# Expert stage of a one-core transformer block: VectorE forms the gated values ahead of the second down chunk's low part instead of behind it

### What is the reference?

```python
def hierarchical_moe(h, w_rg, b_rg, w_re, b_re, w_gate, w_up, w_down):
    ...
    def expert_step(acc, inp):
        wg, wu, wd, cw = inp
        hidden = jax.nn.silu(t @ wg) * (t @ wu)
        return acc + cw[:, None].astype(t.dtype) * (hidden @ wd), None

    out, _ = lax.scan(expert_step, jnp.zeros_like(t), (w_gate, w_up, w_down, combine.T))
    return out.reshape(B, S, D)
```

### What does the change do?

In every tile but the last, VectorE's `hid` goes from behind the low part at p 7 (the second down chunk) to ahead of it, with the waits that belong to it. The last tile had it there already. No operation is added or taken away, and the orders of the other engines stay.

```diff
                 order = LAST_ORDER if last else ORDER
                 for p in range(4, len(order)):
-                    if p == (7 if last else 8):
+                    if p == 7:
                         v.wait_ge(chunk_mm, CHUNKS * j + UP_DONE)
                         v.wait_ge(sil_up, j + 1)
                         if not first:
                             v.wait_ge(hT_mm, j)
                         V.tensor_tensor(hid[:], PS[:, 3, :], sil[:], ALU.mult).then_inc(hid_up, 1)
                     if p == 10:
                         hidden_lo(j)
                     lo_chunk(i, s, p, *order[p])
```

### What does the profiler show before the change?

The page is one execution under the profiler, slowest core; times in us unless marked ns, Lnnn a source line. Parts: engine busy times, 40 slices in busy tenths (PEclk is TensorE's granted clock), DMA queues, the critical chain, the costliest instruction groups (busy, mean ns, idle before and its releaser), DMA issues.

```text
span 1451.3 us, 18009 instructions
## 1 busy us (share of the span) xinstructions
PE 1231.4 (85%) x6132; PEld 971.4 (67%) x6132; DVE 885.3 (61%) x1201; ACT 696.6 (48%) x951; POOL 402.9 (28%) x358
## 2 busy tenths in 40 slices
PE   3799899997999766639997379999999999999990
PEld 2689788885677555534554367777777777777770
DVE  4588421113454477561112568889988888898873
ACT  5500312113545554330111167777777777777752
POOL 5400000002910043223323123233333333333323
PEclk9889999999999978779998599999999999999995
DMA  9746111210110003032111499989776454545417
GB/s 318 221 149 219 53 46 43 58 43 7 38 30 15 0 1 117 1 116 89 73 58 58 125 396 372 373 290 363 266 227 228 122 159 130 150 139 142 147 29 260
DMA packets 106268, 205.89 MB, mean 142 GB/s; under 512 B 4713, under 2 KB 48841, under 8 KB 106225
## 3 DMA queue, kind: packets, MB, share of 16 engines
q1 hardware_dynamic: 96066, 169.51, 33.2%
q0 software_dynamic: 9488, 33.20, 9.6%
q10 hardware_dynamic: 672, 2.62, 0.5%
HBM read 172.24 MB, written 29.93 MB: 139 GB/s over the span
## 4 chain that ended last, share of the span: by engine, by line
PE 59%; DVE 15%; issue 9%; DMA 9%; ACT 7%; POOL 1%; SPq 0%; DVEq 0%; ACTq 0%; POOLq 0%
PE PS L899 8%; PE PS L690 4%; PE PS L691 4%; PE PS L692 4%; DMA wg<-in_expert_w_gate 4%; PE PS L961 4%; DVE w_lo L1761 4%; PE PS L956 4%; PE PS L957 4%; PE PS L720 3%; PE PS L942 3%; PE PS L940 3%; PE PS L941 3%; PE PS L744 2%; ACT w_hi L1269 2%
## 5 line engine op out<-in xcount | busy, mean ns | idle before, releaser
L940 PE MATMUL PS<-w_hi,XT_hi 128*128 128x512 f32 x496 | 200.5, 404 | 7.6 <-DVE w_lo L1761 6.1
L942 PE MATMUL PS<-w_hi,XT_lo 128*128 128x512 f32 x496 | 194.9, 393 | 0.0
L941 PE MATMUL PS<-w_lo,XT_hi 128*128 128x512 f32 x496 | 194.8, 393 | 0.0
L2073 POOL TENSOR_TENSOR w_lo<-wu,w_hi 128x1024 fp32r<-128x1024 f32 x31 | 74.4, 2400 | 361.2 <-ACT w_hi L1269 361.2
L1269 ACT ACTIVATE w_hi<-wu 128x1024 fp32r<-128x1024 f32 x124 | 131.5, 1063 | 49.5 <-PE PS L961 41.1
L1761 DVE TENSOR_TENSOR w_lo<-wg,w_hi 128x1024 fp32r<-128x1024 f32 x124 | 146.2, 1221 | 10.0 <-ACT w_hi L1269 7.8
L1761 DVE TENSOR_TENSOR w_lo<-wd,w_hi 128x1024 fp32r<-128x1024 f32 x124 | 145.9, 1219 | 2.1 <-ACT w_hi L1269 2.1
L1269 ACT ACTIVATE w_hi<-wg 128x1024 fp32r<-128x1024 f32 x124 | 124.5, 1059 | 23.7 <-DMA wg<-in_expert_w_gate 22.9
L1269 ACT ACTIVATE w_hi<-wd 128x1024 fp32r<-128x1024 f32 x124 | 124.1, 1062 | 0.6
L1761 DVE TENSOR_TENSOR w_lo<-wu,w_hi 128x1024 fp32r<-128x1024 f32 x93 | 111.1, 1222 | 13.1 <-ACT w_hi L1269 9.4
L690 PE MATMUL PS<-hT_hi,w_t_hi 128*128 128x512 f32 x272 | 108.9, 400 | 4.1 <-DVE w_t_lo L1406 4.1
(11 more groups left out here) (332 smaller groups left out, 2468.9 us busy)
## 6 DMA issues: line engine op xcount, KB each, us to landing
wg<-in_expert_w_gate SPq DMA_DIRECT2D x16, 2048.0 KB, 14.3
wu<-in_expert_w_up SPq DMA_DIRECT2D x16, 2048.0 KB, 13.4
wd<-in_expert_w_down SPq DMA_DIRECT2D x16, 2048.0 KB, 13.8
ada<-in_w_ada SPq DMA_DIRECT2D x16, 1024.0 KB, 5.3
w_t<-in_w_in SPq DMA_DIRECT2D x17, 512.0 KB, 3.9
ada_first<-in_w_ada SPq DMA_DIRECT2D x8, 1024.0 KB, 9.8
X<-in_x SPq DMA_DIRECT2D x1, 4096.0 KB, 13.8
acc_rows<-X SPq DMA_DIRECT2D x8, 512.0 KB, 2.6
```

The source lines that it names most:

```text
L940: mm(o, XT_hi[s][:, k, :], hi, start=(k == 0), stop=False)
L941: mm(o, XT_hi[s][:, k, :], lo, start=False, stop=False)
L942: m = mm(o, XT_lo[s][:, k, :], hi, start=False, stop=(k == K - 1))
L2073: G_.tensor_tensor(w_lo[:, place(p)], weights(c, 1 - s if nxt else s), w_hi[:, place(p)].bitcast(F32), ALU.subtract).then_inc(lo_pool, 1)
```

### How long did it take before?

| | us |
|---|---|
| median of 3 runs | 1455.08 |
| lowest and highest | 1454.1 and 1455.35 |
| the profiled execution, its own time | 1453.07 |
| its span | 1451.3 |
| TensorE matmul busy in the span | 1231.4 (85%) |
| VectorE busy | 885.3 (61%) |
| ScalarE busy | 696.6 (48%) |
| GpSimd busy | 402.9 (28%) |

### What was predicted before the run?

The prediction took TensorE to bound the expert stage: 29 tiles times a 0.36 us bubble in VectorE's order add 10.4 us, from about 1455 to 1465 us. Its range was 1460.5 to 1468 us, 8 times in 10.

### What happened to the run time?

The kernel now needs 0.72% more time.

The changed kernel took 1465.26 us, the median of 6 runs (1460.91 to 1468.22), against 1454.95 us for the kernel before beside it. The ratio is 1.0072, with a 95% interval of 1.0052 to 1.0093: slower by 10.3 us. The profiled execution took 1462.91 us and its span is 1461.1 us.

The account below looks back on a forecast made before the run.

Parts of the forecast that it names:

- the first stop: TensorE's stop of about 0.3 us before it turns `hid` in each steady tile, which the change removes.
- held by VectorE's order and not by `hidT_hi`: `hidT_lo` stays behind the same VectorE operations, so TensorE's wait for it grows from 0.33 to about 1.0 us.
- A bubble of 0.36 us: VectorE, done with the split at p 6, waits for the last up product; `hidT_lo` starts some 0.36 us later.
- Nothing behind `hidT_lo` gives it back: Behind `hidT_lo` TensorE runs without a stop until the next tile, and VectorE and ScalarE follow it.
- 29 tiles times 0.36 us, 10.4 us: The launch's loss over tiles with this stop; first and last tiles differ, early tiles waiting for loads may hide part.
- The other side: Last up product ends before p 6: about 1455 us; `hidT_hi` holds `hidT_lo`: 1447 us; chances 0.07 unchanged, 0.03 faster.

### Why was the prediction right?

The prediction gave 1465 us, and 1465.26 us was measured. The main cause of the loss is a wait of 0.36 us a tile that the change puts into VectorE's order. VectorE ends the split of the first down chunk (the making of its low part) before TensorE has ended the last up product, and `hid` can't start until then. Before the change that time went into the next split. The run that shows it filled the wait with half of that split and left `hid` ahead of the other half: it took 1455.87 us, where the kernel before took 1453.67 beside it, a difference within the noise, and a steady tile took 18.37 us, where the kernel before has 18.32 and the changed one 18.68.

Point by point:

- *TensorE stops twice a tile for VectorE, and the change takes the first stop away.* Right. The stops for `hid` fell from 31 to 5, and TensorE turns `hid` 0.34 us sooner behind `sil` in a steady tile, where 0.3 was forecast.
- *The time isn't won, because `hidT_lo` is held by VectorE's order and not by `hidT_hi`.* Right. In the changed kernel `hidT_hi` is ready 1.6 us before `hidT_lo` starts, and TensorE's weight load waits 1.10 us for it, where 1.0 was forecast and 0.33 stood before. That row counts more than is lost: by the starts of its matmuls TensorE loses 0.96 us there, and 0.20 before. With `hidT_lo` moved one split forward the stop vanished.
- *A bubble of 0.36 us enters, and `hidT_lo` starts that much later.* Right. It starts 0.37 us later behind `sil` (10.34 for 9.97 us), and a steady tile takes 0.35 us more. With `hid` moved one split further the bubble was 1.44 us and `hidT_lo` started 1.54 us later than in the kernel before.
- *Nothing behind `hidT_lo` gives it back.* Right in the steady tiles: the last 24 spacings are longer by 0.35 us each, 8.45 us together.
- *29 tiles times 0.36 us, 10.4 us.* The sum came out (10.3 us; 9.8 us between the two traces' spans), but its count of tiles did not, and that the total still fits is in part luck. The 24 steady spacings gave 8.45 us. The six at the stage's start gave 1.3 us between them: two of them 0.35 each, as forecast; the first 1.2 us less than before; the fourth 1.8 more; and the two that wait for loads nothing. The forecast had said that the first tile differs and that loads may hide part, and hadn't sized either. Why the fourth grew by 1.8 us is open.
- *The other side: no bubble and no change, or a gain if `hidT_hi` held `hidT_lo`.* Neither held. Yet a gain was near: with `hidT_lo` one split sooner in both kernels, the same move of `hid` took the launch from 1449.23 to 1440.47 us.

The Trainium skill, "Trainium Architecture — The Big Picture", section "Inside one NeuronCore", says that each engine has an instruction stream of its own and that the engines meet only through semaphores. This case agrees: VectorE stood 27 times ahead of `hid` until TensorE's last up product had ended. In a steady tile of the changed kernel ScalarE's copy for the next split was ready near 1154.9 us (the second of four that began at 1152.83 and took 4.05), and VectorE, waiting at 1155.5, did not run that split first.

### What carries over to other kernels?

Before an operation is moved forward in an engine's order, look up when its last input arrives: if that is later than the slot's start, the difference is lost to everything behind it, here 0.36 us in each tile. Then look at which operation of that engine the bottleneck asks for next. A value that comes sooner is worth nothing while its successor stands behind the same work, and it pays once the successor is moved as well: the two moves together gave 13.2 us, where one alone lost 10.3 and the other alone gained 4.4. Work in a smaller piece can fill such a gap; here one more operation cost 0.06 us a tile.

### What did the runs show of the hardware that was not expected?

A stop of TensorE of about 2 us cost more than itself in 13 tiles of one run. With `hid` two places sooner than in the kernel before, TensorE stopped once a tile, 2.24 us by the weight load's row. Behind that stop the granted clock fell to 0.50 in 13 tiles, matmuls of 128x512 then followed each other 0.43 us apart in place of 0.23, and each such tile took 1.6 us more. In the 16 others with the same stop the matmuls kept their 0.23 us and the clock, where it was read, stayed at 1.00; what decides between the two is not shown. Behind the stops of 1.10 us in the steady tiles of the changed kernel it stayed there too.

The Trainium skill, "TensorE: Matmul & The Clock Gate", section "What's actually happening", names the two levels, 1.2 and 2.4 GHz, with the idle engine falling to the lower; the matmuls of this trace show both, the granted clock 0.50 being the lower one.
